# The first shift and scale as TensorE rows in four column groups, by chunks of 256 features

### What is the reference?

```python
mod = (jax.nn.silu(c) @ ada_w[l] + ada_b[l]).reshape(B, 3 * N_SUB, 1, D_MODEL)

def sublayer(x, i, fn):
    shift, scale, gate = mod[:, 3 * i], mod[:, 3 * i + 1], mod[:, 3 * i + 2]
    h = rms_norm(x, norm_pre[l, i]) * (1.0 + scale) + shift
    return x + RES_WEIGHTS[i] * gate * rms_norm(fn(h), norm_post[l, i])

x = sublayer(x, 0, lambda h: swiglu(h, ffn1_w_gate[l], ffn1_w_up[l], ffn1_w_down[l]))
x = sublayer(x, 1, lambda h: token_mixer(h, ...))
x = sublayer(x, 2, lambda h: swiglu(h, ffn2_w_gate[l], ffn2_w_up[l], ffn2_w_down[l]))
```

### What does the change do?

Both first modulations are rows on TensorE. `silu_col` sits in column 0 of a padded tile of 32 columns; the eight feature tiles of a block go in turn to four groups of 32 output partitions, two tiles to each group. ScalarE copies all 128 partitions of a row of 256 features, and a product with a column of ones adds the four groups and gives columns. Shift and scale blocks alternate, with the weights of units 0 and 1 among them. Both parts of `x` are loaded before any block. Units 0 and 1 are computed chunk by chunk. The transposes of chunks 2 and 3 go to `py`.

```diff
-ROW_BLOCKS = {0: ADA, 5: 3, 8: 3}
+ROW_BLOCKS = {0: ADA, 1: ADA, 5: 3, 8: 3}
-STREAM = [ADA0[n] for n in (0, 1, 4, 2, 3, 5, 6)] + [("gu", 0), ADA0[7], ("gu", 1)]
+FIRST = [ADA0[m * ADA + n] for n in range(ADA) for m in range(2)]
+STREAM = FIRST[:2] + [("gu", 0)] + FIRST[2:4] + [("gu", 1)] + FIRST[4:]
...
+        silu_pad, tanh_col = sb("silu_pad", [P, KT, 32]), sb("tanh_col", [P, KT])
+        silu_col = silu_pad[:, :, 0]
+        mod_rows = xn[:, 0:2 * PAIR].rearrange("p (i n) -> p i n", i=2)
...
+        def first_at(n):
+            at = 512 * (n % 2)
+            return ph[:, at:at + PAIR], ph[:, at + PAIR:at + PAIR + 2]
+        def t_bank(s, jj):
+            if s == 0 and jj >= 2:
+                return py[:, (jj - 2) * 512:(jj - 1) * 512]
+            return bank(jj if s else jj + 2)
...
 SyncE:
+            sp.dma_start(x_own[:, :], x_own_d).then_inc(x_in, 16)
+            sp.dma_start(x_halo[0:HALO, :], x_halo_d).then_inc(xh_in, 16)
...
-                if n == 3:
-                    sp.wait_ge(c_mm, 1)
-                    sp.dma_start(x_own[:, :], x_own_d).then_inc(x_in, 16)
-                    sp.dma_start(x_halo[0:HALO, :], x_halo_d).then_inc(xh_in, 16)
 ScalarE:
+            def first_row(n):
+                a.wait_ge(row_mm, n + 1)
+                if n >= 2:
+                    a.wait_ge(col_mm, n - 1)
+                act_fn(mod_rows[:, n % 2, :], first_at(n)[0], ACT.Copy).then_inc(row_r, 1)
...
-            modulation_row()
-            for half in range(2):
-                h_hi(0, half)
-                split_hi(HALVED[0], half * D, (half + 1) * D)
-            for jj in range(2, 4):
+            for jj in range(4):
+                first_row(2 * jj)
+                first_row(2 * jj + 1)
                 h_hi(0, jj)
-            for half in range(2):
-                split_hi(HALVED[1], half * D, (half + 1) * D)
+                if jj < 2:
+                    for half in range(2):
+                        split_hi(HALVED[jj], half * D, (half + 1) * D)
 VectorE:
-            adas(ADA0[4:5])
             first_norms()
-            adas(ADA0[5:6])
-            modulation(0, 0, KT)
-            adas(ADA0[6:7])
...
+            for jj in range(4):
+                modulation(0, 2 * jj, 2 * jj + 2)
+                modulation(1, 2 * jj, 2 * jj + 2)
+                if INPUT_BY[0][jj] == "V":
+                    h_full(0, jj)
+                h_lo(0, jj)
+                if jj < 2:
+                    for half in range(2):
+                        split_lo_half(HALVED[jj], half)
 TensorE:
+            def first_rows(n):
+                src, landed, count = raw_at(FIRST[n])
+                pe.wait_ge(landed, count)
+                if n >= 2:
+                    pe.wait_ge(mods_r, n - 1)
+                for k in range(KT):
+                    g = k % 4
+                    last = mm(first_at(n)[0][32 * g:32 * g + 32, :], silu_pad[:, k, :], src[:, k * PAIR:(k + 1) * PAIR],
+                              start=k < 4, stop=k >= 4)
+                last.then_inc(row_mm, 1)
+            def first_cols(n):
+                pe.wait_ge(row_r, n + 1)
+                for i in range(2):
+                    last = mm(first_at(n)[1][:, i:i + 1], mod_rows[:, n % 2, i * P:(i + 1) * P], ones[:, 0:1],
+                              start=True, stop=True)
                 last.then_inc(col_mm, 1)
+            def first_units(f, *chunks):
+                hi, lo = split_of(("gu", f))
+                pe.wait_ge(silu_r, 1)
+                for jj in chunks:
+                    pe.wait_ge(h_lo_r, max(jj, f) + 1)
+                    for n in range(2):
+                        pe.wait_ge(lo_r, 2 * f + n + 1)
+                        last = project(bank(2 * f + n), 0, hi[:, n * D:(n + 1) * D], lo[:, n * D:(n + 1) * D],
+                                       range(2 * jj, 2 * jj + 2))
+                        if jj == 3:
+                            last.then_inc((gate_mm, up_mm)[n], 1)
+            def start():
+                first_rows(0)
+                first_rows(1)
+                transposes(0)
+                first_cols(0)
+                first_cols(1)
+                for jj in range(1, 4):
+                    first_rows(2 * jj)
+                    first_cols(2 * jj)
+                    first_units(0, jj - 1)
+                    if jj == 3:
+                        first_units(1, 2)
+                    first_rows(2 * jj + 1)
+                    first_cols(2 * jj + 1)
+                    if jj == 2:
+                        first_units(1, 0, 1)
+                first_units(0, 3)
+                first_units(1, 3)
...
-                for f in range(NF):
+                for f in range(2, NF):
                     gate_up(f)
...
-            row_part(0, range(ADA))
-            row_down()
-            transposes(0)
+            start()
             ffn1()
```

More of the change, by code:

```diff
@@ L169, in build_program @@
         silu_c = sb("silu_c", [P, D])
-        silu_col, tanh_col = sb("silu_col", [P, KT]), sb("tanh_col", [P, KT])
-        c_row = x_halo[0:1, :]
+        silu_pad, tanh_col = sb("silu_pad", [P, KT, 32]), sb("tanh_col", [P, KT])
+        silu_col = silu_pad[:, :, 0]
+        c_row = gate_b[0:1, :]
         gB, uB = sb("gB", [P, TOK[0]]), sb("uB", [P, TOK[0]])
@@ L232, in build_program @@
         gate_buf = (ybuf, gate_b, x_halo)
-        mod_row = xn[0:1, :]
+        mod_rows = xn[:, 0:2 * PAIR].rearrange("p (i n) -> p i n", i=2)
         raw_in = [sem(f"raw_in{i}") for i in range(RAW)]
@@ L323, in mods_at @@
         def mods_at(m, j=KT - 1):
-            return m + 1 + (m > 1 or m == 1 and j >= KT // 2)
+            return len(FIRST) + m - 1 if m > 1 else 2 * (j // 2) + m + 1
         def wait_split(eng, b):
@@ L373, in _ @@
             pool.memset(eps_col[:, :], EPS)
+            pool.memset(silu_pad[:, :, :], 0.0)
             one(pool.memset(ident[:, :], 0.0))
@@ L424, in _ @@
             loads = iter(range(8))
-            def modulation_row():
-                a.wait_ge(row_mm, ADA)
-                act_fn(mod_row, ph[0:1, :], ACT.Copy).then_inc(row_r, 1)
+            def first_row(n):
[3 more added lines that the diff above has]
+                act_fn(mod_rows[:, n % 2, :], first_at(n)[0], ACT.Copy).then_inc(row_r, 1)
             def load_table(fn):
@@ L467, in h_hi @@
                     j = 2 * jj + i
-                    last = act_fn(hf[:, n % 2, i * T:(i + 1) * T], bank(jj)[:, i * T:(i + 1) * T], ACT.Identity,
+                    last = act_fn(hf[:, n % 2, i * T:(i + 1) * T], t_bank(s, jj)[:, i * T:(i + 1) * T], ACT.Identity,
                                   bias=modcol[:, 3 * s, j:j + 1], scale=amul[:, s, j:j + 1])
@@ L681, in ada @@
                     accum_out=modacc[:, m, j:j + 1]).then_inc(ada_used, 1)
-                if m == 1 and j % 4 == 3:
-                    modulation(m, j - 3, j + 1)
-                elif m not in (1, 7) and j == KT - 1:
+                if m != 7 and j == KT - 1:
                     modulation(m, 2 * ROW_BLOCKS.get(m, 0), KT)
@@ L694, in modulation @@
                 s, part, at = m // 3, m % 3, slice(first, end)
-                if m == 0:
-                    dve.wait_ge(col_mm, 1)
+                if m > 1:
+                    dve.wait_ge(ada_used, 2 * (DVE_ADAS.index(("ada", ADA * m + (end - 1) // 2)) + 1))
                 else:
-                    dve.wait_ge(ada_used, 2 * (DVE_ADAS.index(("ada", ADA * m + (end - 1) // 2)) + 1))
+                    dve.wait_ge(col_mm, first + m + 1)
                 def of(n):
                     return cols[:, n + first:n + end]
-                ins = STT(modcol[:, m, at], ph[:, at] if m == 0 else modacc[:, m, at], 0.5, of(ADAB + KT * m),
+                ins = STT(modcol[:, m, at], modacc[:, m, at] if m > 1 else first_at(m)[1], 0.5, of(ADAB + KT * m),
                           ALU.mult, ALU.add)
@@ L785, in h_full @@
                     j = 2 * jj + i
-                    last = TS(hf[:, n % 2, i * T:(i + 1) * T], bank(jj)[:, i * T:(i + 1) * T],
+                    last = TS(hf[:, n % 2, i * T:(i + 1) * T], t_bank(s, jj)[:, i * T:(i + 1) * T],
                               amul[:, s, j:j + 1], modcol[:, 3 * s, j:j + 1], ALU.mult, ALU.add)
@@ L939, in _ @@
             dve.wait_ge(thcol_r, 1)
+            dve.wait_ge(const_r, 1)
             STT(silu_col[:, :], tanh_col[:, :], 1.0, cols[:, CCOL:CCOL + KT], ALU.add, ALU.mult).then_inc(silucol_r, 1)
@@ L1121, in transposes @@
                 pe.wait_ge(xhat_r, s + 1)
-                if s == 0:
-                    pe.wait_ge(silu_r, 1)
                 if s == 1:
@@ L1132, in transposes @@
                         if s < 2:
-                            nc.tensor.transpose(bank(jj)[:, i * T:i * T + HALO], sbuf_s[0:HALO, d],
+                            nc.tensor.transpose(t_bank(s, jj)[:, i * T:i * T + HALO], sbuf_s[0:HALO, d],
                                                 ident[0:HALO, 0:HALO])
```

(8 more changed lines are left out.)

### What did one profiled run look like?

How to read it: one execution, slowest core, us unless ns; L and a number is a source line. 1 busy time by engine, 2 the same in 40 slices (tenths; PEclk the granted TensorE clock), 3 DMA queues, 4 the chain that set the end, 5 groups by cost and what they waited for, 6 DMA issues and landing times.

```text
span 459.8 us, 6726 instructions; the slowest of 8 cores (447.3 to 459.8 us)
## 1 busy us (share of the span) xinstructions
PE 406.1 (88%) x2036; PEld 328.6 (71%) x2036; DVE 354.8 (77%) x599; ACT 243.4 (53%) x364; POOL 23.3 (5%) x44
## 2 busy tenths in 40 slices
PE   5878999989988998887996986879968999999993
PEld 1235999978877987765386986765456888878882
DVE  2238677988898789888777999996779987767853
ACT  2166556365536543656733577464485556646631
POOL 1000000000000000000025080010000000000000
PEclk9975899999999999998999798959997888878886
DMA  7999999799999999989218996852999799999001
GB/s 225 310 354 329 339 342 341 232 278 327 331 302 334 325 290 307 331 289 278 75 48 233 296 320 213 288 161 93 288 314 305 238 321 326 341 336 346 21 1 46
DMA packets 16970, 120.40 MB, mean 262 GB/s; under 512 B 1891, under 2 KB 2019, under 8 KB 2468
## 3 DMA queue, kind: packets, MB, share of 16 engines
q1 hardware_dynamic: 16934, 119.97, 81.0%
HBM read 119.44 MB, written 0.52 MB: 261 GB/s over the span
## 4 chain that ended last, share of the span: by engine, by line
PE 40%; DVE 24%; issue 18%; ACT 10%; DMA 5%; DVEq 1%; ACTq 0%; SPq 0%
DVE w_lo L665 6%; DVE raw L680 6%; ACT w_hi L415 5%; DMA raw<-ada 5%; PE pgu L1296 5%; PE pgu L1295 5%; PE pgu L1300 5%; PE pgu L1169 4%; PE py L1205 3%; PE ph L1144 3%; PE py L1206 3%; PE py L1207 3%; PE pgu L1167 1%; DVE a_f L830 1%; PE ph L1227 1%
## 5 line engine op out<-in xcount | busy, mean ns | idle before, releaser
L665 DVE TENSOR_TENSOR w_lo<-raw,w_hi 128x2048 fp32r<-128x2048 f32 x75 | 170.5, 2285 | 16.0 <-ACT w_hi L415 15.9
L1169 PE MATMUL pgu<-h,w_hi 128*128 128x384 f32 (+1 forms) x464 | 142.2, 374 | 7.4 <-DVE gs L998 3.9
L415 ACT ACTIVATE w_hi<-raw 128x2048 fp32r<-128x2048 f32 (+1 forms) x79 | 145.5, 1860 | 0.1
L1167 PE MATMUL pgu<-h,w_lo 128*128 128x192 f32 (+1 forms) x406 | 105.7, 260 | 0.1
L1169 PEld LDWEIGHTS pgu<-h,w_hi 128*128 128x128 f32 x464 | 89.1, 198 | 14.1 <-issue 13.9
L1167 PEld LDWEIGHTS pgu<-h,w_lo 128*128 128x128 f32 x406 | 81.3, 200 | 0.5 <-issue 0.5
L680 DVE SCALAR_TENSOR_TENSOR raw<-raw,silu_c 128x1024 f32<-128x1024 f32 x52 | 62.8, 1222 | 9.9 <-DMA raw<-ada 9.9
L1144 PE MATMUL ph<-raw,silu_col 128*1 128x256 f32 x160 | 39.0, 403 | 6.2 <-DMA raw<-ada 6.2
L1295 PE MATMUL pgu<-w_hi,h 128*128 128x512 f32 x88 | 40.2, 457 | 3.8 <-DVE w_lo L665 2.1
L1205 PE MATMUL py<-w_hi,act 128*128 128x512 f32 x94 | 39.3, 419 | 1.2 <-DVE act L846 1.2
L1206 PE MATMUL py<-w_lo,act 128*128 128x512 f32 x94 | 39.2, 417 | 0.0
(11 more groups left out here) (201 smaller groups left out, 487.6 us busy)
## 6 DMA issues: line engine op xcount, KB each, us to landing
raw<-ada SPq DMA_DIRECT2D x36, 1024.0 KB, 9.7
raw<-gu SPq DMA_DIRECT2D x22, 1024.0 KB, 10.9
raw<-dn SPq DMA_DIRECT2D x22, 1024.0 KB, 10.6
raw<-g SPq DMA_DIRECT2D x22, 1024.0 KB, 14.2
raw<-w_in SPq DMA_DIRECT2D x7, 1024.0 KB, 6.8
raw<-w_out SPq DMA_DIRECT2D x4, 1024.0 KB, 11.9
x_own_sb<-x_own SPq DMA_DIRECT2D x1, 512.0 KB, 14.7
y<-x_own_sb SPq DMA_DIRECT2D x2, 256.0 KB, 2.3
```

The source lines that it names most:

```text
L415: act_fn(split_of(b)[0][:, first:end], src[:, first:end], ACT.Copy).then_inc(hi_r, 1)
L665: TTo(lo, raw_at(b)[0], hi.bitcast(F32), ALU.subtract).then_inc(lo_r, 1)
L1167: mm(to, wlo[:, w], h_hi, start=False, stop=False)
L1169: last = mm(at, whi[:, w], h_k, start=k == 0, stop=k == KT - 1)
```

### How fast was the old version?

| | us |
|---|---|
| median of 3 executions | 461.99 (457.65 to 463.15) |
| the profiled execution's own time | 461.35 |
| span of its slowest core (4) | 459.8, mean granted clock 0.895 |
| spans of the other cores | 447.3 to 459.6 |
| busy on core 4: TensorE, VectorE, ScalarE | 406.1, 354.8, 243.4 |

### What was expected?

Until the second FFN unit is done, weight arrivals and work after the last modulation block bound the kernel. Arrival near 40 us plus following work gives 45, units end near 49; 462 less 6 is about 456 us, between 450 and 461.

### What happened to the run time?

The kernel now needs 2.9% more time.

The changed kernel takes 475.44 us (473.34 to 476.68, 4 runs), the kernel before 462.56 us on the same chip (4 executions). The ratio is 1.029 (95% interval 1.019 to 1.039): about 13 us, 2.9%, slower; the interval leaves open whether it is more than 2%. Ratios with an interval leave out executions in a slower state, in which the cores of one half of the chip show a lower granted clock (one of the ten of the last variant, 473.93 us, among them); the medians keep them. The profiled execution took 474.46 us; its slowest core is again core 4, span 472.9 us. TensorE is busy 417.4 us, VectorE 346.7, ScalarE 245.7.

What follows compares the result with a forecast made beforehand.

Steps and rivals of the forecast that it cites:

- The last block is there near 40 us, and its rows follow at once: Start: tenth in the stream, the last modulation block lands near 40 us; its matmuls, 1.5 us, are added directly.
- The work behind the last block: Before the FFN: copy and two small matmuls 1 us, modulation 0.6, scaling, rounding and remainder 2.
- Column groups side by side: Modulation rows on TensorE: four groups running together cost about a quarter, 1 to 2 us a block, under 3.2 for landing.
- The way to the slower side that was named: Start: groups run in turn, eight blocks cost 3.4 us each, twice that at half clock; about 468 us; slower: chance 0.07.
- The units end near 49, 5 to 7 us sooner: First two FFN units: matmuls end near 49 us, 5 to 7 sooner; the second's ended at 54.72 before.
- A shift at the start reaches the end: Steady part: pace kept, no waiting for data, so the start's gain should reach the end; it could lose a little.
- TensorE's clock, low again at the start: Start: clock at 0.52 again, as TensorE still waits between blocks; last chunk of both units 2.5 us full, 4.6 half.
- VectorE relieved: Before the FFN: the scale, on VectorE at 1.22 us a half block, goes through TensorE instead.

Runs made afterwards that it cites:

- the last variant: The changed kernel with only TensorE's queue reordered (rows of a pair back to back, then both turns, then unit chunks): 455.69 us, kernel before 453.92 on the same chip.

### Why was the prediction wrong?

**The cause.** The order in TensorE's fixed queue cost the time. In the changed kernel the rows of each modulation block stood behind the turn of the block ahead of it (the product that makes columns of its row), which waits for ScalarE's copy, in two of six cases itself behind two weight splits; and, for every scale block but the first and for the last shift block, behind chunks of FFN units, which need weight splits. The rows of the last block ran at 53.0 us. VectorE's gate sum of unit 0, the first thing that it does with that unit's matmuls, came at 59.8 us instead of 50.4. With TensorE's order alone changed, the rows of a pair back to back and the unit chunks behind them, the sum came at 50.7 us and the kernel took 1.0026 times the kernel before (1.0002 to 1.0049). With only ScalarE's and VectorE's order changed it stayed at 60.9 us and 1.0231 times. The loss is therefore in the order of TensorE's instructions, not in the column groups, nor in the other load order, nor in moving the scale to TensorE: the repaired kernel has all of these. Which half of the new order does it, the rows of a pair back to back or the chunks behind the turns, was not separated.

**The last block is there near 40 us, and its rows follow at once.** The first half held: in the kernel with only TensorE reordered, the eighth block of the stream landed at 34.15 us, and two more at 3.1 us each (1.05 MB at 339 GB/s) put the tenth near 40.3, an estimate. The second half is the step that failed. The forecast added its terms on to the arrival of the last block, as if TensorE were waiting for data, and put the wait for TensorE's queue at nothing. In the changed kernel TensorE waited for data only for the first two of the eight blocks, and began the last one's rows at 53.0 us, 13 us after it was there. A sum of "arrival, then work" holds only if the queue is empty on arrival, and the diff showed what stood in it.

**The work behind the last block.** Predicted were 3.6 us from the end of its rows to the first matmul of the last chunk; it took 4.2 (54.1 to 58.3 us), 0.6 us more.

**Column groups side by side.** Right. Eight matmuls of 128x256 took 1.07 us at the higher level, against 3.61 us with one column each before, 3.4 times less; 1.93 us at the lower. The Trainium skill says so as well (TensorE: Matmul & The Clock Gate, Part 3 on packing small matmuls: tiles of the array run concurrently, 2.38 times measured for three column tiles), and the trace agrees, with 3.4 times for four column groups. The way to the slower side that was named, groups one after the other with 468 us, did not happen; the kernel got slower on another way, which the prediction had no term for.

**"The units end near 49, 5 to 7 us sooner."** This counted unit 1's last matmul, and that was a wrong milestone too. In the kernel before, unit 1's matmuls ended at about 55 us but its sum was made at 58.6; in every variant it came 8.2 us behind unit 0's, whether unit 1 was begun by chunks or whole, since ScalarE and VectorE have splits and unit 0's activation in between. Only unit 0's end counts, and beginning unit 1 early could bring nothing. With unit 1 computed whole behind unit 0 and all else as changed, unit 0's sum stayed at 60.7 us: TensorE's durations were those of the lower level again, and the same rows took 1.94 instead of 1.07 us. With the rows of a pair back to back in all queues, the same edit brought unit 0's sum from 50.7 to 49.0 us.

The forecast didn't set its terms beside the same point of the kernel before. By its terms the last modulation is ready at 40 + 1.5 + 1 + 0.6 = 43.1 us. VectorE's last modulation step of the kernel before, and of the kernel with only TensorE's order changed (55.77 us in the changed kernel):

```profile
42.91 0.16 DVE L707 SCALAR_TENSOR_TENSOR amul<-modcol,cols_sb 128x4 f32<-128x4 f32 x1
```

```profile
46.78 0.16 DVE L718 SCALAR_TENSOR_TENSOR amul<-modcol,cols_sb 128x2 f32<-128x2 f32 x1
```

By its own terms the forecast gained nothing at this point, 43.1 us against 42.9, and even in TensorE's better order the step comes 3.9 us later than before. The change also moved the last modulation block from the ninth to the tenth place of the stream, behind the weights of unit 1. This speaks for why the repaired kernel is level with the kernel before and not 6 us ahead; no run with that block in the ninth place shows it.

**TensorE's clock, low again at the start.** Right for the most part, by durations: those of the lower level up to the rows that end at 44.8 us, of the higher one from 45.5 to 58.8, and of the lower one again in most of the last chunk of both units, which took 4.1 us (58.3 to 62.5 us), within the 2.5 to 4.6 forecast.

**A shift at the start reaches the end.** Right for the first FFN, with the other sign: 9.4 us at unit 0, 9.2 at unit 17 and 9.2 at the last unit. The other 3.9 us of the profiled core (459.8 to 472.9 us in span) come later. The windows of core 4 from 212 to 460 us, before and after (the sixth figure is the granted clock):

```profile
212.00:460.00 248.00, 218.75 (x1027) 173.22 (x1025) 194.20 (x323) 139.35 (x216) 21.14 (x24) 0.85 0.69 220
```

```profile
212.00:460.00 248.00, 229.12 (x1022) 182.01 (x1021) 198.58 (x322) 142.70 (x217) 20.94 (x24) 0.80 0.71 228
```

The clock granted there was 0.80 against 0.85, and TensorE was busy 10.4 us longer in this stretch, in which the changed kernel's work is some 9 us behind. On a chip where the granted clock of this stretch was 0.91 to 0.93, the kernel with TensorE's order as changed and only ScalarE and VectorE reordered took 10.5 us over the kernel before, with unit 0's sum at 57.1 to 61.3 us over its cores (48.8 to 51.0 in the kernel before, on the first chip): about the shift alone. That the lower clock made the 3.9 us is thus likely, not shown, and why the changed kernel was granted less there was not tested.

**VectorE relieved.** Its busy time fell by 8.1 us (354.8 to 346.7). In the kernel before its scale products did stand in the chain of waits ahead of the first FFN units:

```profile
41.40 1.15 DVE raw L680 x2
43.02 1.23 DVE w_lo L671
```

Taking them away brought nothing: what replaced them, the rows, copy and turn of the last blocks, ends later (last modulation step at 46.8 us in TensorE's better order, at 42.9 before).

### What carries over to other kernels?

When work is moved to an engine with a fixed queue, write down that queue for each chunk, with the way to the other engines and back, before summing durations: what stands ahead of the last arrival counts, not the arrival. Put independent arrivals' work back to back, and the work that needs a round trip behind it. And before doing a later unit ahead of time, check which engine makes its first result needed: here 8.2 us of ScalarE and VectorE work lay between the units in every variant. And set each forecast point beside the same point of the kernel before.

### What did the runs show of the hardware?

- The granted clock of the profile stood at 1.00 from 11 to 58 us in the changed kernel, while matmuls of 128x384 took 0.57 us until 42.9, as they did in the kernel before at a granted 0.50 (40 to 49 us); from 46.9 us they took 0.36. From 58.9 to 62 us the granted clock read 0.50, and they took 0.57 again. Durations of one shape, not the granted clock alone, told the level (1.2 or 2.4 GHz) in the first stretch. The Trainium skill warns of it (TensorE: Matmul & The Clock Gate, Part 1, "Seeing it yourself": clock events in traces have been seen to be unreliable).
- In the changed kernel TensorE was busy from 14.7 to 25.6 us without a gap, with column-group rows, transposes and turns, at the durations of the lower level (1.93 us for a block's rows). The higher level shows first in the turn at 45.46 us (0.58 us, against 0.98 for the turns before), behind 2.4 us of FFN matmuls, the rows of a block (42.81 us, still 1.94 us) and a wait of 0.71 us. In the kernel with only TensorE reordered it shows first in the turns at 28.96 us (1.02 us for two blocks, against 1.71 at 22.8 us), before any FFN matmul, behind rows, transposes and turns without a gap from 15.5 to 28.1 us.
- With nothing else for TensorE in between, the way from a block's rows over ScalarE's copy of 128x256 to the turn cost it at least 0.71 us of idle time. Where the rows of a second block stood in between, it cost 0.17 us at the least.
